# Decoder layer, feed-forward part: all seven block products with a joined 512-column operand, two partial results kept elsewhere

### What does this kernel compute?

```
h = rmsnorm(x, norm2_g[l])
u = causal_dwconv(jnp.einsum('bsd,df->bsf', h, ffn_up[l]), ffn_conv[l])
u_gate, u_val = jnp.split(u, 2, axis=-1)
x = x + jnp.einsum('bsf,fd->bsd', jax.nn.silu(u_gate) * u_val, ffn_down[l])
```

### What does the change do?

The first and the fourth product take the wide form, so `product_pe` has it alone. The right halves that arise now have to be kept and added:

- First product: ScalarE copies bank A's right half into `p1_low` (256 columns, the place that was `p5`) ahead of its copy of the left half; VectorE adds `p1_low` to the left half of `ug` ahead of the two additions that stood there.
- Fourth product: ScalarE copies both halves of bank C, 512 columns, into the left half of `uv` and the left half of `low`, where it had copied 256 columns into `p5`. Both places are in use earlier in the step, so the copy waits for the value tile's convolution (`conv_v7`) and for this step's first `corner` (`c_v` at 3k+4), where it had waited for the last one of the step before (3k+3). VectorE adds both into the right half of `uv`, where it had added `p5`.
- The last copy of the step waits for the step's third `corner`.

```
-            def product_pe(pe, bank, moving, wide, fresh, done):
+            def product_pe(pe, bank, moving, fresh, done):
...
-                        if wide:
-                            nc.tensor.matmul(both, w_h, x.rearrange("p h n -> p (h n)"),
-                                             start=new, stop=last, skip_group_check=True)
-                        else:
-                            nc.tensor.matmul(main, w_h, x[:, 0, :], start=new, stop=False, skip_group_check=True)
-                            nc.tensor.matmul(main, w_h, x[:, 1, :], start=False, stop=False, skip_group_check=True)
+                        nc.tensor.matmul(both, w_h, x.rearrange("p h n -> p (h n)"),
+                                         start=new, stop=last, skip_group_check=True)
                         m = nc.tensor.matmul(main, w_l, x[:, 0, :], start=False, stop=last, skip_group_check=True)
...
 (step_act)
                 act.wait_ge(q_used, q(2))
+                nc.scalar.activation(p1_low[:], A[:, HALF:], ACT.Copy)
                 copy_out(act, ug[:, 0:HALF], A[:, 0:HALF])
...
                 act.wait_ge(q_used, q(9))
-                act.wait_ge(c_v, st.at(3, 3))
-                copy_out(act, p5[:], C[:, 0:HALF])
+                act.wait_ge(conv_v7, st.at(2, 8))
+                act.wait_ge(c_v, st.at(3, 4))
+                copy_out(act, P5_LOW, halves(C))
...
                 act.wait_ge(q_used, q(18))
+                act.wait_ge(c_v, st.at(3, 6))
                 copy_out(act, UV0_LOW, halves(A))
...
 (step_dve)
                 dve.wait_ge(cp_a, st.at(5, 7))
+                added(dve, ug[:, 0:HALF], p1_low[:])
                 added(dve, ug[:, 0:HALF], PB[2][:, 0:HALF])
                 corner(dve, ug[:, 0:HALF], PB[2][:, HALF:])
...
                 dve.wait_ge(cp_a, st.at(5, 10))
-                corner(dve, uv[:, HALF:], p5[:])
+                added(dve, uv[:, HALF:], uv[:, 0:HALF])
+                corner(dve, uv[:, HALF:], low[:, 0:HALF])
```

More of the change, by code:

```diff
@@ L1599, in program @@
         fwg = sb(c5, "ffn_wg", [P, 2, 6 * GT])
-        p5, ones_f = sb(c5, "ffn_p5", [P, HALF]), sb(c5, "ffn_ones", [P, P])
+        p1_low, ones_f = sb(c5, "ffn_p1_low", [P, HALF]), sb(c5, "ffn_ones", [P, P])
         g_at = -(-nc.sbuf_base // 32) * 32
@@ L1763, in program @@
             UG1_LOW, UV1_LOW, UV0_LOW = flat[:, 1:6:4, :], flat[:, 3:6:2, :], flat[:, 2:5:2, :]
+            P5_LOW = UV0_LOW
             us = (ug, uv)
@@ L1869, in step_pe @@
                 pe.wait_ge(cp_a, st.at(5, 1))
-                product_pe(pe, A, Y11, False, True, False)
+                product_pe(pe, A, Y11, True, False)
                 pe.wait_ge(c_v, st.at(3, 1))
-                product_pe(pe, Bk, Y21, True, True, True)
+                product_pe(pe, Bk, Y21, True, True)
                 down_quarter_pe(pe, st, down, 0)
                 pe.wait_ge(cp_a, st.at(5, 7))
-                product_pe(pe, A, T2, True, False, False)
+                product_pe(pe, A, T2, False, False)
                 pe.wait_ge(c_v, st.at(3, 2))
-                product_pe(pe, C, T1, False, True, False)
+                product_pe(pe, C, T1, True, False)
                 down_quarter_pe(pe, st, down, 1)
                 pe.wait_ge(cp_a, st.at(5, 9))
-                product_pe(pe, C, Y22, True, False, True)
+                product_pe(pe, C, Y22, False, True)
                 down_quarter_pe(pe, st, down, 2)
@@ L1883, in step_pe @@
                 pe.wait_ge(cp_a, st.at(5, 8))
-                product_pe(pe, A, T3, True, False, False)
+                product_pe(pe, A, T3, False, False)
                 down_quarter_pe(pe, st, down, 3)
                 pe.wait_ge(cp_a, st.at(5, 10))
-                product_pe(pe, A, T4, True, False, True)
+                product_pe(pe, A, T4, False, True)
             def tap_of(group, v, k, j):
```

### What did one profiled run look like?

One profiled execution on the slowest core, in us unless ns is written; L12 is line 12 of the kernel. 1 busy time (PEld: TensorE's weight loads), 2 busy tenths in 40 slices (PEclk: granted clock), 3 DMA queues, 4 the chain that ended last, 5 costly groups with the idle time before them and its releaser, 6 DMA issues.

```text
span 2505.0 us, 35030 instructions
## 1 busy us (share of the span) xinstructions
PE 2449.6 (98%) x13048; PEld 2060.1 (82%) x13048; DVE 1813.2 (72%) x2964; ACT 1141.3 (46%) x2080; POOL 0.3 (0%) x6
## 2 busy tenths in 40 slices
PE   8999999999999999999999999999999999999997
PEld 5888888777888667887888888888888888888885
DVE  6676666543364675338788888888888888888886
ACT  5444433323243453235555555555545555555543
POOL 0000000000000000000000000000000000000000
PEclk9999999999999999999999999999999999999998
DMA  4421122222334124213233333333333333333332
GB/s 171 152 72 51 56 70 71 75 73 104 115 136 178 43 84 152 101 65 112 89 102 102 102 102 102 107 109 106 108 106 108 103 102 103 108 102 101 102 114 80
DMA packets 72651, 252.82 MB, mean 101 GB/s; under 512 B 10128, under 2 KB 10256, under 8 KB 60732
## 3 DMA queue, kind: packets, MB, share of 16 engines
q1 hardware_dynamic: 72508, 250.91, 30.1%
HBM read 242.97 MB, written 13.15 MB: 102 GB/s over the span
## 4 chain that ended last, share of the span: by engine, by line
PE 54%; DVE 1%; ACT 0%; issue 0%; DVEq 0%; ACTq 0%
PE bank L1834 18%; PE bank L1815 15%; PE bank L1820 10%; PE bank L1795 4%; PE bank L1818 3%; PE bank L1819 3%; PE bank L1859 1%; DVE x_t L2399 0%; PE bank L2216 0%; DVE rms_row L2396 0%; DVE x_t L2019 0%; PE bank L2212 0%; PE bank L1802 0%; DVE head_out L2000 0%; DVE head_out L1998 0%
## 5 line engine op out<-in xcount | busy, mean ns | idle before, releaser
L1627 ACT ACTIVATE w_hi_far<-w_raw_far 128x512 fp32r<-128x512 f32 x768 | 483.8, 631 | 578.1 <-PE bank L1820 242.6
L1633 DVE TENSOR_TENSOR w_lo_far<-w_raw_far,w_hi_far 128x512 fp32r<-128x512 f32 x768 | 519.9, 686 | 162.9 <-ACT w_hi_far L1627 157.3
L1820 PE MATMUL bank<-y_parts,w_lo_far 128*128 128x256 f32 x2240 | 626.2, 280 | 0.0
L1815 PE MATMUL bank<-y_parts,w_hi_far 128*128 128x512 f32 x1600 | 564.7, 392 | 0.0
L233 PE MATMUL bank<-h_hi,w_hi 128*128 128x512 f32 x1056 | 446.9, 423 | 11.2 <-DVE w_lo L193 8.8
L1820 PEld LDWEIGHTS bank<-y_parts,w_lo_far 128*128 128x128 f32 x2240 | 421.0, 188 | 6.2
L1834 PE MATMUL bank<-ffn_g,w_hi_far 128*128 128x512 f32 x1280 | 424.8, 392 | 0.0
L233 PE MATMUL bank<-h_lo,w_hi 128*128 128x512 f32 x1056 | 416.1, 394 | 0.0
L233 PE MATMUL bank<-h_hi,w_lo 128*128 128x512 f32 x1056 | 414.9, 393 | 0.0
L1815 PEld LDWEIGHTS bank<-y_parts,w_hi_far 128*128 128x128 f32 x1600 | 300.4, 188 | 66.0
L193 DVE TENSOR_TENSOR w_lo<-w_raw,w_hi 128x512 fp32r<-128x512 f32 x312 | 203.9, 685 | 176.1 <-ACT w_hi L184 174.6
(11 more groups left out here) (319 smaller groups left out, 2855.0 us busy)
## 6 DMA issues: line engine op xcount, KB each, us to landing
w_raw_far<-in_ffn SPq DMA_DIRECT2D x167, 512.0 KB, 3.9
w_raw<-in_weights SPq DMA_DIRECT2D x77, 1024.0 KB, 5.0
w_raw_far<-in_ffn SPq DMA_DIRECT2D x162, 256.0 KB, 3.8
w_raw_far<-in_weights SPq DMA_DIRECT2D x8, 1024.0 KB, 4.9
x_t<-in_x_t SPq DMA_DIRECT2D x7, 1024.0 KB, 9.5
bias_rows<-bias_row SPq DMA_DIRECT2D x10, 512.0 KB, 7.2
mix_scratch<-head_out SPq DMA_DIRECT2D x14, 256.0 KB
out<-x_t SPq DMA_DIRECT2D x7, 512.0 KB, 2.7
```

What stands on the lines that cost most here:

```text
L1627: nc.scalar.activation(f_hi[:, act_q.n % FAR, :], src, ACT.Copy).then_inc(hi_done, 1)
L1633: nc.vector.tensor_tensor(f_lo[:, s, :], src, f_hi[:, s, :].bitcast(F32), ALU.subtract).then_inc(lo_done, 1)
L1815: nc.tensor.matmul(both, w_h, x.rearrange("p h n -> p (h n)"), start=new, stop=last, skip_group_check=True)
L1820: m = nc.tensor.matmul(main, w_l, x[:, 0, :], start=False, stop=last, skip_group_check=True)
```

### How fast was the old version?

| | |
|---|---|
| runs | 2506.89 us median of 3 (2506.76 to 2507.26) |
| the profiled execution | 2506.73 us, of which the trace spans 2505.0 us |
| TensorE busy | 2449.6 us, 98% of the span |
| VectorE busy | 1813.2 us, 72% |
| ScalarE busy | 1141.3 us, 46% |
| DMA queues | 30.1% of 16 engines' span |

### Faster or slower?

Slower: a run takes 1.1% more time than it did.

The changed kernel takes 2536.68 us (median of 4 runs, 2536.01 to 2536.90) against 2507.07 us before (4 runs, 2506.76 to 2507.62): a ratio of 1.0114, 95% interval 1.0102 to 1.0126, 29.6 us more. The forecast was 2534, range 2524 to 2543. The profiled execution took 2536.52 us, with a span of 2534.7.

A forecast was written before the change was run, and what follows sets the result against it. TensorE's stream was taken to bound the kernel, busy for 98% of the span. From 2506.73 us, 3.0 for the shorter stream came off and 30.4 for holds went on: 2534.1 us, on the median 2534.3; range 2525 to 2542, widened by 1 us.

The forecast's parts named there:

- The place and the chain: At TensorE's fifth product: it waits for ScalarE's copy of bank C, which waits for VectorE's first corner of the step.
- The hold comes in each step but the first: TensorE is held in 39 of 40 steps, as VectorE's run is tied to TensorE anew: 30.4 us.
- The rival of a single hold: VectorE keeps the time gained while TensorE stands, so the hold comes once: 2504.5 us, 5 in 100.
- Its size: TensorE's hold ahead of the fifth product: 1507.22 - 1506.44 = 0.78 us a step, bounds 0.54 and 0.98.
- the refill: The second matmul behind the stop comes 0.31 us after the first, not 0.23: another 0.08 us.
- ScalarE's start: ScalarE's copy of bank C starts 0.04 us after the first corner's end, at 1506.43.
- TensorE's behind the copy: TensorE's weight load follows ScalarE's copy after 0.10 us, its matmul 0.03 later, at 1507.14.
- The stream: Joined matmuls in the first and fourth products save TensorE 4.7 ns a pair, 640 pairs 3.0 us.
- The link of an addition: VectorE's added addition ahead of the first corner takes 0.44 us, 0.10 of it for the link.
- Nothing else is late: Low half behind the corner has 2.3 us to spare; high half starts some 0.6 us later, its quarter 5.5 after 1506.52.
- The rival with a second hold: ScalarE, late behind the copy, causes another hold of 0.4 us in every step: 2549.7 us, 5 in 100.
- The signs: Changed profile: 39 idle times of some 0.7 us before the wide product's line, step 31.28 us, 1280 fewer 256-column matmuls.

The follow-up runs named there:

- the first experiment: The changed kernel without ScalarE's wait for the step's first corner ahead of the copy of bank C: 2502.37 us, ratio 0.9985.
- the fifth experiment: The changed kernel without the wait for the corner, with two more linked operations of 256 columns ahead of the corner: 2502.27 us, ratio 0.9983.
- the eighth: The changed kernel with p1_low added right behind the first corner, waiting for its result, instead of two operations ahead of it: 2518.50 us, ratio 1.0043.

### Why was the prediction right, point by point?

- **The place and the chain** (the fifth product, behind ScalarE's copy, behind the first corner) were right; taking the wait out gave some 34 us back, and with the wait in place every experiment that moved the corner's end moved the time with it.
- **The hold comes in each step but the first.** Right: 39 waits of TensorE. The rival of a single hold is out, and the profiles show why: the head of VectorE's run comes 0.46 us ahead of the step's first matmul in all of them (median of the steps; 1489.35 for 1489.81 before, 1495.54 for 1496.00 changed), held or not, so VectorE's run starts anew behind TensorE. The operation ahead of the corner that was paid in every step agrees.
- **Its size** was forecast as 0.78 us a step; the starts give (0.98 - 0.23) + (0.33 - 0.23) = 0.85 to 0.86. Link by link: the corner later by 0.455, not 0.44; ScalarE 0.115 behind it, not 0.04; the copy 0.60, not 0.58; TensorE's load and matmul together 0.05 behind the copy, not 0.10 + 0.03; the refill 0.10, not 0.08. Four terms were too small and one too large; together they make 0.83, and the 0.03 left lies in where corner and TensorE meet: without a hold the corner ends 0.01 us ahead of the fifth product (the first experiment), where the forecast had 0.05. The two largest misses, ScalarE's start (0.075 too small) and TensorE's behind the copy (0.08 too large), cancel, and that the sum is so close is luck to that extent. ScalarE's start was taken from a release with a single wait, which takes 0.034 us in the median of the steps.
- **The stream** shortened by 3.6 us in the changed kernel, where 3.0 were forecast: the loop, first to last start, is 1252.62 us against 1223.04, so 29.6 us longer, and the holds in it make 33.2 (33.7 of lengthened gaps, less 0.4 that before had too). The Trainium skill ("TensorE: Matmul & The Clock Gate", section "Back-to-back issue gap") would have had 1.6 us; the two kernels with all products wide and no hold gained more than 4, of which the joined matmuls' own share isn't shown apart, since the untouched ones sped up too.
- **The link of an addition.** Taken as 0.44 us with its wait against 0.34 without. The two operations of the fifth experiment start 0.46 us apart, the corner and the unlinked low half behind it 0.34 (1505.32 to 1505.66); in the eighth, where the addition behind the same corner waits for its result, it starts after 0.45 (1509.42 to 1509.87). The rule of the Trainium skill ("VectorE: DVE Perf Modes", section "The DRAIN you can't avoid") that the semaphore costs nothing extra does not hold for operations that wait for each other: the wait on the own result costs 0.1 us. Raising a semaphore alone is another matter, since the corner raises one too and is followed after 0.34.
- **Nothing else is late.** The high half behind the copy started 0.8 us later in the step (16.97 us behind the step's first start before, 17.74 now, medians), where 0.6 was forecast, and no second hold came; TensorE has idle time before no other product line. The rival with a second hold is out.
- **The signs.** The step was to be 31.28 us and is 31.33, VectorE's run was to be 0.44 longer and is 0.47, and the products' matmuls of 256 columns are down by 1280 and those of 512 up by 640. With the stream's gain alone the kernel would have been 2503.7 us by the forecast; the first experiment gave 2502.4.

### What carries over to other kernels?

When a result moves into a place that is already in use, the wait that guards it decides more than the work: look up which instruction signals it, where that stands in its engine's queue, and who waits behind the one that waits. Here joining the matmuls gains 4 to 5 us as soon as the copy waits for the convolution, which is enough, and loses 30 when it also waits for a sum that does not use those places. The version without the wait, 2502.0 to 2502.4 us, beats both kernels, by 0.15% with an interval of 0.06 to 0.24%. If such a wait is needed, put the signalling operation ahead of whatever can stand behind it in its queue.

### What did the runs show of the hardware that I had not expected?

- With three waits ahead of one ScalarE instruction, the one that is met last costs 0.115 us until the start when it is named last, and 0.033 when it is named first; with two waits, named last, 0.093, and a single one takes 0.034 (L1895 behind L1991, before).
- A copy of 512 columns out of a bank took 0.597 us when ScalarE had stood idle until the release, 0.580 in a queue that ran.
- Behind a hold TensorE's first distance between starts is 0.33 to 0.34 us and not 0.23, in all held kernels: a short stop costs 0.10 us beyond its own length. Its weight load starts 0.05 us behind ScalarE's copy.
- The average distance between the starts of the same matmuls differs by 1 ns between kernels, and did so again in a second profile of two of them (above); its cause was not looked for.
